# Hybrid backbone step on one core: merge weights loaded during attention, DeltaNet norms by token tile, fused mask and maximum, dummy matmuls

**Trace summary.** The page is one execution under the profiler, slowest core; times in us unless marked ns, Lnnn a source line. Parts: engine busy times, 40 slices in busy tenths (PEclk is TensorE's granted clock), DMA queues, the critical chain, the costliest instruction groups (busy, mean ns, idle before and its releaser), DMA issues. The chain is left out here.

```text
span 5962.9 us, 70049 instructions
## 1 busy us (share of the span) xinstructions
PE 5125.3 (86%) x24724; PEld 3488.9 (59%) x24724; DVE 3372.0 (57%) x7435; ACT 2137.7 (36%) x5664; POOL 2060.3 (35%) x1844
## 2 busy tenths in 40 slices
PE   7978898988888888888778788889888888888887
PEld 6767887984444444444277678889844444444432
DVE  3365553127676667676534556521376766676665
ACT  3231233114444444444331311331244444444443
POOL 2123430214444444444321234202144444444443
PEclk9888998999999999999988889989999999999999
DMA  4310011229999999999833100122399999999998
GB/s 143 121 45 8 1 44 57 75 86 419 421 421 420 414 417 417 417 412 418 364 125 121 45 8 1 44 66 66 109 421 421 421 420 416 414 416 418 408 421 359
DMA packets 320093, 1526.29 MB, mean 256 GB/s; under 512 B 36051, under 2 KB 133027, under 8 KB 153589
## 3 DMA queue, kind: packets, MB, share of 16 engines
q0 software_dynamic: 185792, 1343.45, 54.5%
q1 hardware_dynamic: 131284, 176.16, 8.8%
q10 hardware_dynamic: 2656, 2.11, 0.1%
HBM read 1516.56 MB, written 5.05 MB: 255 GB/s over the span
## 5 line engine op out<-in xcount | busy, mean ns | idle before, releaser
L2211 PE MATMUL pb<-x_ring,x_diags 128*128 128x512 f32 x5120 | 2528.6, 617 | 451.3 <-ACT x_diags L2100 450.1
L2007 DVE CUSTOM_DVE_ANT_0 x_ring<-x_ring,h 128x1024 f32<-128x1024 f32 x1280 | 1567.9, 1225 | 978.5 <-DMA x_ring<-in_p_uv,x_idx 972.6
L1952 POOL DMA_INDIRECT x_ring<-in_p_uv,x_idx x1280 | 1390.5, 1086 | 1887.8 <-PE pb L2211 1734.1
L2211 PEld LDWEIGHTS pb<-x_ring,x_diags 128*128 128x128 f32 x5120 | 874.5, 190 | 1342.7 <-ACT x_diags L2100 717.6
L2092 ACT ACTIVATE x_dots<-x_dots 128x1 f32<-128x1 f32 x1280 | 259.2, 203 | 1647.7 <-DVE x_dots L2007 1646.7
L2180 PEld LDWEIGHTS pb<-h2T,Wq 128*128 128x128 f32 x2560 | 464.6, 192 | 517.7 <-issue 515.8
L2100 ACT ACTIVATE x_diags<-identity,x_coefs 128x128 f32<-128x128 f32 x1280 | 513.9, 401 | 41.9
L2180 PE MATMUL pb<-h2T,Wq 128*128 128x128 f32 x2560 | 475.9, 276 | 1.4 <-ACT h2T L2117 1.4
L254 PE MATMUL pb<-e_Whi,hS_hi 128*128 128x256 f32 x1280 | 381.9, 298 | 38.2 <-DVE e_Wlo L1837 38.2
L2096 ACT ACTIVATE x_coefs<-x_dots,x_fv 128x1 f32<-128x1 f32 x1280 | 376.8, 294 | 42.1 <-DVE x_fv L2014 0.5
L255 PE MATMUL pb<-e_Wlo,hS_hi 128*128 128x256 f32 x1280 | 359.1, 281 | 0.0
(11 more groups left out here) (410 smaller groups left out, 8048.9 us busy)
## 6 DMA issues: line engine op xcount, KB each, us to landing
adaW<-in_ada_w SPq DMA_DIRECT2D x40, 1024.0 KB, 10.2
e_Wg<-in_w_in SPq DMA_DIRECT2D x24, 1024.0 KB, 6.1
x_ring<-in_p_uv,x_idx POOLq DMA_INDIRECT x1280, 15.2
m_W<-in_w_in SPq DMA_DIRECT2D x16, 1024.0 KB, 5.4
Wq<-in_p_wq SPq DMA_DIRECT2D x8, 2048.0 KB, 17.4
g_W<-in_w_in SPq DMA_DIRECT2D x10, 1024.0 KB, 5.7
yT<-in_ada_w SPq DMA_DIRECT2D x8, 1024.0 KB, 5.4
a_W<-in_w_in SPq DMA_DIRECT2D x8, 1024.0 KB, 6.0
```

Of the source, the lines that this page charges most:

```text
L1952: G.indirect_dma_start(ring[:, n % RING, :], None, table, bass.IndirectOffsetOnAxis(ap=idx[:, i % LIVE, s:s + 1], axis=0)).then_inc(row_in ...
L2007: V.tensor_tensor_reduce(out=ring[:, n % RING, 0:DM], in0=ring[:, n % RING, 0:DM], in1=h2[:, t, :], scale=1.0, scalar=0.0, op0=ALU.mult, o ...
L2211: last = mm(pb[2 * (t % 2) + j][:, :], diag[:, n % DRING, :], ring[:, n % RING, DM + 512 * j:DM + 512 * j + 512], start=(h == 0 and s == 0 ...
```

**Starting point.**

| | before |
|---|---|
| median of 3 runs | 5968.06 us |
| lowest to highest | 5964.17 to 5973.18 us |
| profiled execution, its own time | 5964.51 us |
| its span in the trace | 5962.9 us |
| TensorE busy | 5125.3 us, 86% |
| VectorE busy | 3372.0 us, 57% |
| ScalarE busy | 2137.7 us, 36% |
| GpSimd busy | 2060.3 us, 35% |
| granted TensorE clock, mean | 0.951 |

**Task.**

```python
# _layer: three mixers side by side, then a gated sum, then PEER
y_m = mlstm(...); y_g = gdn(...); y_a = attention(...)
mix = sum(sigmoid(gate_i) * (y_i @ w_br_i) for i in (m, g, a)) @ w_out
x = x + gt1 * mix
x = x + gt2 * peer(rms(x) * (1 + sc2) + sh2)

def _gdn_branch(...):                       # DeltaNet, 4 heads x 128
    qkv = jax.nn.silu(_dwconv(gqkv, conv_w)).astype(F32)
    q, k, v = split(qkv)
    q = _l2n(q) * (G_DH ** -0.5)            # x * rsqrt(sum(x*x) + 1e-6) over each head's 128 channels
    k = _l2n(k)
    ...chunked delta rule, both directions

def _attn_banded(...):                      # 8 query heads, 2 key/value heads x 64
    s_loc = where(valid, q @ k_window * A_SCALE, -inf); s_ctx = q @ k_ctx * A_SCALE
    p = _sink_softmax(concat([s_loc, s_ctx]), sink)   # the row maximum, exp, sum with the sink
    o = p @ v
```

**Modification.** The DeltaNet norm block works by tile of 128 tokens: k, q and v are transposed to tokens first, squared there and summed along the free axis, root and reciprocal are taken of 8 numbers for each token, k and q are multiplied, and k and q are transposed back to channels. In attention the mask and the row maximum are one `tensor_tensor_reduce` for each head in the four masked tiles. Merge's first gate chunk and first branch chunk are loaded during attention, and GpSimd makes the chunk's high part there. Merge lies in the same stage as DeltaNet and attention. Six dummy matmuls of 128x512 are put ahead of the products in the opening of each projection whose weights weren't already begun (one in DeltaNet, one in attention), and ahead of PEER's key transposes.

```diff
                 with stage():
                     stage_deltanet(l, g_O)
-                    stage_attention(l, g_O)
-                with stage():
-                    stage_merge(l)
+                    with ExitStack() as ahead:
+                        stage_merge(l, *stage_attention(l, g_O, ahead))
...
+        def warm(bank, n):
+            for _ in range(n):
+                mm(pb[bank][:, :], ident, x[:, 0, 0:512], start=True, stop=True)
...
+                        if base:
+                            warm(7, 6)
                         if "tensor" in beside:
                             beside["tensor"](pe)
...
+                    right = lambda name, shape, dt=f32: ahead.enter_context(nc.sbuf_tensor(name, shape, dt, side="right"))
+                    W0, Wr0 = right("e_Wg0", [P, KD, CW]), right("e_Wr0", [P, 4, CW])
+                    W0hi = right("e_Whi0", [P, KD, CW], f32r)
+                    merge_sems = e_w, e_wb, e_hi, e_lo = [[sem(f"e_{n}{i}") for i in range(2)] for n in ("gate_w_in", "branch_w_in")] + [sem("e_w_hi"), sem("e_w_lo")]
                     with nc.Block() as block:
                         @block.sync
                         def _(sp):
                             sp.dma_start(amask[:, :], A["consts"][:, COFF["amask"][0]:COFF["amask"][0] + 896]).then_inc(a_mask_in, 16)
+                            sp.dma_start(W0[:, :, :], dram_cols(A["w_in"], l, O_GATE, CW)).then_inc(e_w[0], 16)
+                            sp.dma_start(Wr0[:, :, :], A["w_br_m"][l, :, 0:CW].rearrange("(k p) n -> p k n", p=P)).then_inc(e_wb[0], 16)
                             sp.wait_ge(a_mask_in, 16)
+
+                        @block.gpsimd
+                        def _(pool):
+                            pool.wait_ge(e_w[0], 16)
+                            G.tensor_copy(W0hi[:, :, :], W0[:, :, :]).then_inc(e_hi, 1)
+                            pool.wait_ge(e_hi, 1)
...
                                     if t:
-                                        V.scalar_tensor_tensor(out=sc[:, b, h, 0:nk[t]], in0=pb[i % 4][:, 0:nk[t]], scalar=A_SCALE,
-                                                               in1=amask[:, mask_at[t]:mask_at[t] + nk[t]], op0=ALU.mult, op1=ALU.add).then_inc(a_msk, 1)
+                                        V.tensor_tensor_reduce(out=sc[:, b, h, 0:nk[t]], in0=pb[i % 4][:, 0:nk[t]], in1=amask[:, mask_at[t]:mask_at[t] + nk[t]],
+                                                               scale=A_SCALE, scalar=-3.0e38, op0=ALU.add, op1=ALU.max,
+                                                               accum_out=mx[:, b, 0, h:h + 1]).then_inc(a_msk, 1)
                                     else:
                                         V.tensor_scalar(sc[:, b, h, 0:nk[t]], pb[i % 4][:, 0:nk[t]], A_SCALE, None, ALU.mult).then_inc(a_msk, 1)
                                 dve.wait_ge(a_msk, 8 * t + 8)
-                                link(V.tensor_reduce(mx[:, b, 0, :], sc[:, b, :, 0:nk[t]], AX.X, ALU.max))
+                                if not t:
+                                    link(V.tensor_reduce(mx[:, b, 0, :], sc[:, b, :, 0:nk[t]], AX.X, ALU.max))
                                 link(V.tensor_tensor(mx[:, b, 0, :], mx[:, b, 0, :], sink[:, :], ALU.max))
...
+                    sq = sb(cst, "g_sq", [P, 2, 2, 512])
+                    qn = sb(cst, "g_qn", [P, 2, 512])
+                    ms = sb(cst, "g_ms", [P, NT, 2, 4])
+                    tiles_of = lambda first, t: qkv[:, first:first + 4, t * P:(t + 1) * P]
+                    raw_k, raw_q, raw_v = pb[0:2], pb[2:4], pb[4:6]
                     with nc.Block() as block:
...
+                        @block.tensor
+                        def _(pe):
+                            def to_tokens(t):
+                                for first, bank, done, freed in ((4, raw_k[t % 2], g_ktr, g_kn), (0, raw_q[t % 2], g_qtr, g_qn), (8, raw_v[t % 2], g_vtr, g_vte)):
+                                    if t >= 2:
+                                        pe.wait_ge(freed, t - 1)
+                                    for h in range(4):
+                                        last = tr(bank[:, h * P:(h + 1) * P], qkv[:, first + h, t * P:(t + 1) * P], ident)
+                                    last.then_inc(done, 1)
+
+                            def to_channels(t):
+                                for src, bank, ready, done, freed in ((kt[:, t, :], pb[6], g_kn, g_kbk, g_kch), (qn[:, t % 2, :], pb[7], g_qn, g_qbk, g_qch)):
+                                    pe.wait_ge(ready, t + 1)
+                                    if t:
+                                        pe.wait_ge(freed, t)
+                                    for h in range(4):
+                                        last = tr(bank[:, h * P:(h + 1) * P], src[:, h * P:(h + 1) * P], ident)
+                                    last.then_inc(done, 1)
+
+                            to_tokens(0)
+                            to_tokens(1)
+                            for t in range(NT):
+                                if t + 2 < NT:
+                                    to_tokens(t + 2)
+                                to_channels(t)
 
                         @block.scalar
                         def _(act):
...
+                            def q_back(t):
+                                act.wait_ge(g_qbk, t + 1)
+                                S.activation(tiles_of(0, t), v4(pb[7][:, :]), ACT.Copy).then_inc(g_qch, 1)
+
+                            for t in range(NT):
+                                for j, (bank, done) in enumerate(((raw_k[t % 2], g_ktr), (raw_q[t % 2], g_qtr))):
+                                    act.wait_ge(done, t + 1)
+                                    if t >= 2:
+                                        act.wait_ge(g_ss, 2 * (t - 2) + j + 1)
+                                    S.activation(sq[:, t % 2, j, :], bank[:, :], ACT.Square).then_inc(g_sq, 1)
+                                act.wait_ge(g_ms, t + 1)
+                                S.activation(ms[:, t, :, :], ms[:, t, :, :], ACT.Sqrt).then_inc(g_sr, 1)
+                                act.wait_ge(g_vtr, t + 1)
+                                S.activation(vt[:, t, :], raw_v[t % 2][:, :], ACT.Copy).then_inc(g_vte, 1)
+                                if t:
+                                    q_back(t - 1)
+                            q_back(NT - 1)
 
                         @block.vector
                         def _(dve):
...
+                            link = chain("dve", dve)
+                            def k_back(t):
+                                dve.wait_ge(g_kbk, t + 1)
+                                V.tensor_copy(tiles_of(4, t), v4(pb[6][:, :])).then_inc(g_kch, 1)
+
+                            for t in range(NT):
+                                for j in range(2):
+                                    dve.wait_ge(g_sq, 2 * t + j + 1)
+                                    V.tensor_reduce(ms[:, t, j, :], sq[:, t % 2, j, :].rearrange("p (h e) -> p h e", h=4), AX.X, ALU.add).then_inc(g_ss, 1)
+                                dve.wait_ge(g_ss, 2 * t + 2)
+                                link(V.tensor_scalar(ms[:, t, 0, :], ms[:, t, 0, :], EPS, None, ALU.add))
+                                V.tensor_scalar(ms[:, t, 1, :], ms[:, t, 1, :], float(DH), DH * EPS, ALU.mult, ALU.add).then_inc(g_ms, 1)
+                                if t:
+                                    k_back(t - 1)
+                                dve.wait_ge(g_sr, t + 1)
+                                link(V.reciprocal(ms[:, t, :, :], ms[:, t, :, :]))
+                                for j, (out, bank, done) in enumerate(((kt[:, t, :], raw_k[t % 2], g_kn), (qn[:, t % 2, :], raw_q[t % 2], g_qn))):
+                                    if j and t >= 2:
+                                        dve.wait_ge(g_qbk, t - 1)
+                                    V.tensor_tensor(v4(out), v4(bank[:, :]), ms[:, t, j, :, None].to_broadcast([P, 4, DH]), ALU.mult).then_inc(done, 1)
+                            k_back(NT - 1)
...
-        def stage_merge(l):
-            e_w, e_wb = [[sem(f"e_{n}{i}") for i in range(2)] for n in ("gate_w_in", "branch_w_in")]
-            (e_hi, e_lo, e_gt, e_g, e_b, e_sg, e_pr, e_ad, e_tr, e_mhi, e_mlo, e_o, e_om, e_x) = [sem("e_" + n) for n in (
-                "w_hi", "w_lo", "gt_in", "gate_product", "branch_product", "sigmoid", "gated", "added", "transposed", "m_hi", "m_lo",
+        def stage_merge(l, W0, W0hi, Wr0, merge_sems):
+            e_w, e_wb, e_hi, e_lo = merge_sems
+            (e_gt, e_g, e_b, e_sg, e_pr, e_ad, e_tr, e_mhi, e_mlo, e_o, e_om, e_x) = [sem("e_" + n) for n in (
+                "gt_in", "gate_product", "branch_product", "sigmoid", "gated", "added", "transposed", "m_hi", "m_lo",
                 "out_product", "out_gated", "x_updated")]
             BR = (A["w_br_m"], A["w_br_g"], A["w_br_a"])
             with ExitStack() as st:
```

(19 more changed lines are left out.)

**After the run.** The kernel now needs 0.95% less time.

| | before | after |
|---|---|---|
| median | 5970.62 us (4 runs, 5964.17 to 5973.66) | 5913.95 us (4 runs, 5907.91 to 5917.23) |
| ratio after to before | | 0.9905, 95% interval 0.9888 to 0.9923 |
| profiled execution, its own time | 5964.51 us | 5907.91 us |
| its span | 5962.9 us | 5906.2 us |
| TensorE / VectorE busy | 5125.3 / 3372.0 us | 5124.8 / 3350.7 us |

A forecast was written before the change was run, and what follows sets the result against it. PEER, paced by gathers, is untouched; savings in stages running behind one another reach the end, twice. 12 + 4 + 9 - 1 + 2 = 26 us a layer, 52 in all: 5916 us, 8 times in 10 between 5888 and 5936.

The forecast's parts named there:

- The norm block: DeltaNet's serial chain of about 44 us was to become five token tiles, 32 us with filling and draining: 12 us saved.
- about 5.5 us a tile: VectorE's pace per token tile in DeltaNet's norms: two reductions, a copy, two multiplies, each about 0.65 us, plus small operations and waits.
- Merge's opening: From the last attention copy to merge's first low part, 18.7 us was to become about 4.5: 14 us saved, net 9.
- the clearing: Behind merge, the clearing was to come back, estimated at 5 us.
- The landmark of the forecast: End of merge's first low part, at 976.9 us before, 18.7 us after the last attention copy's end; about 4.5 us forecast.
- a wait for the second chunk: In merge, the second chunk's load may have to be waited for, costing 1 us.
- Attention's fused mask: Attention's VectorE loses four masked reductions, most of 16.8 us; operation near 617 ns; TensorE allows at most 8.6 us, 4 taken.
- The dummy matmuls: Lying in waits for weights, they keep up a clock worth perhaps 2 us a layer.
- The clock falling in attention: Added TensorE work lowers attention's clock from 0.86 to 1.2 GHz level, 71 us becoming about 120; about 6010 us; slower: 0.02.
- ScalarE's tables: A smaller loss: roots and squares by turns could each load the tables again; no size given.

**Why the prediction was right, and where its terms were off.**

The forecast was 5916 us, 52 us faster; 5913.95 us and 56.7 us were measured. The main cause of the outcome is the DeltaNet norm block done by token tile: its stretch fell from 44.2 to 22.5 us in each layer, the kernel of before with this part alone was 32 us faster (ratio 0.9949), and the changed kernel with the old block put back was 32 us slower (36 us when each is set against the kernel before as measured beside it). The sum came out close partly because errors cancelled:

- **The norm block, forecast 12 us a layer.** It gave 21.7, and this is the term that was sized most wrongly. The step that failed was the pace of "about 5.5 us a tile": the five larger VectorE operations of 0.6 to 0.7 us each are all there, but the waits that I had added are filled by the next tile's work, and a tile takes 3.75 us. With the tiles put one after another a tile takes 6.92 us and the block 35.3 us. Done in series the new form is 8.9 us shorter than the old block, and the overlap gives the other 12.8 us. The old block was a serial chain with an operation on 8 partitions, as I had said, but I didn't read the clock there: eight pairs of spreading matmuls ran at the 1.2 GHz level. With TensorE kept busy ahead of them, the stretch with the multiplies took 12.3 instead of 15.8 us.
- **The recurrence behind the norm block, forecast nothing.** Its code is the same, and it took 321.3 and 324.3 us instead of 317.6 and 317.5. With the new norm block alone, TensorE was busy 284.9 instead of 280.4 us there for the same work at a granted clock of 0.90 instead of 0.93. This took back 4 to 7 us a layer. Why the clock is lower there stays open.
- **Merge's opening, forecast 14 us earlier and 5 us given back.** It was 14.8 us earlier, and 7.5 us came back. The mechanism was right, the clearing, taken as 5 us, was sized too small: the stretch behind merge went from 3.4 to 11.3 us. The landmark of the forecast, the end of the first low part, came 2.6 us after the last copy where it had come 18.7 us after it, and 4.5 us had been forecast; TensorE began merge's products there. With this part alone the kernel was 14.3 us faster. Of the 1 us put down for a wait for the second chunk nothing is seen on TensorE: ScalarE waited 10.5 us for that chunk, until 939.1 us, while TensorE was busy 7.37 of the 7.4 us from 935.9 us on, at a granted clock of 0.66 (0.73 in the same part of the kernel before).
- **Attention's fused mask, forecast 4 us a layer.** The operation's price was right (620 ns against 617), the gain was not there. The query loop took 76.7 us on average over eight stretches with the fused form and 77.1 over eight without, which is less than either spreads (75.6 to 77.5, and 76.3 to 77.8). VectorE's 14.5 us of saved work became waiting for TensorE. No run changed the mask alone, so this rests on the stretches.
- **The dummy matmuls, forecast 2 us a layer.** The stretches in which they lie are 3.7 us a layer shorter on average, and the whole time without them is 2 us higher, within the uncertainty.

So 12 + 4 + 9 - 1 + 2 = 26 us stood against about 21.7 - 5.3 + 1.3 + 7.3 + 3.1 = 28.1 us a layer in the traces: norm block, recurrence, query loop, merge's opening less the clearing, and the two projections. The clock falling in attention, named as the way to a slower kernel, didn't come; it rose from 0.88 over the first layer's query loop to 0.92, and over all traces it was 0.85 to 0.92 with the fused form and 0.85 to 0.90 without. ScalarE's tables were not loaded again and again either: the trace has one table load in the norm block.

**What to carry to other kernels.**

A normalisation over a head is cheap where the head's channels lie along the free axis: five reciprocals of 8 numbers on 128 partitions took 0.19 us each where one of 640 numbers on 8 partitions took 4.14 us, and the transposes around it overlap tile by tile. Cost such a block by the operations of its busiest engine alone once there are enough tiles to overlap, and look at the clock's column of the old block before subtracting. When a stage's end is taken away, its clearing isn't: look for where it comes back, and expect nothing from work taken off an engine that waits for another one.

**What the runs showed of the hardware.**

- The clock fell to the 1.2 GHz level during matmuls with a contraction of 8 partitions though the trace's records show TensorE busy without a gap for the 5 us ahead of it (an 8x512 matmul 590 ns, then 1,056).
- The recurrence, the same in all kernels, took 317.2 to 324.3 us in the traces, at granted clocks of 0.93 to 0.90. Its average is 318.3 us in the eight stretches behind the old norm block (317.2 to 320.6), and 321.8 us in the six behind the new one with overlapped tiles (318.2 to 324.3). That a shorter block before it leaves less clock for it is suggested by this, not shown: single stretches go the other way, as 318.2 us behind a block of 22.7 us and 321.2 us behind one of 35.8 us (the tiles one after another).
- The mLSTM part, which no kernel here changed, took 292.0 to 304.8 us, at granted clocks of 0.85 and 0.81 at these ends. This is more than most of the parts tested are worth, so small parts had to be read from their own stretches.
- GpSimd made the high part of a chunk, 128x2048, in 1.89 us, no longer than ScalarE with its 1.91 us, by the trace's records.
